# Twenty unread products on TensorE in two load waits of a hybrid attention and retention layer

## What was changed

TensorE runs twelve products between the third and the fourth condition block, ahead of the wait for the fourth block's load, and eight more behind the fourth block, ahead of the wait for the query weights. Each multiplies the same 128 x 128 piece of `scG` with 512 columns of `scG` into bank 4. No engine reads the result; the first query chunk later starts anew in that bank. Both calls first wait for `scG`.

```diff
+        def unread_products(count):
+            e.wait_ge(v_step, 3)
+            e.wait_ge(v_scG, 1)
+            for _ in range(count):
+                e.matmul(bank(4), scG[:, 0, :], scG[:, 0:4, :], start=True, stop=True)
+
         e.wait_ge(v_scT, 1)
         for g in range(4):
+            if g == 3:
+                unread_products(12)
             e.wait_ge(d_wa[g], 16)
             for jj in range(4):
                 for kc in range(8):
                     ins = e.matmul(bank(g, jj * 18, jj * 18 + 18), stage[g][:, kc, jj * 128:(jj + 1) * 128], scT[:, kc, :],
                                    start=kc == 0, stop=kc == 7)
             ins.then_inc(t_cond, 1)
+        unread_products(8)
```

## What the kernel has to compute

```python
cond = silu(c) @ w_ada + b_ada                 # shift, scale, gate
h = x * (1 + scale) + shift
z = h @ w_in                                   # q_a k_a v_a g_a q_r k_r v_r g_r
# group A: sliding-window attention (window 128, sinks), times silu(g_a)
# group B: retention in chunks of 128, group norm, times silu(g_r)
y = concat(A, B) @ w_out
x = LayerNorm(alpha * x + gate * y)
```

## The kernel as it stood

| what | value |
|---|---|
| time, median of 3 | 697.75 us (697.65 to 699.54) |
| profiled execution | 697.67 us, span of its slowest core (core 1) 696.1 us |
| spans of all cores | 688.7 to 696.1 us |
| TensorE busy | 610.7 us (88%) |
| VectorE, ScalarE, GpSimd busy | 532.9, 342.5, 344.4 us |
| TensorE busy in 0 to 40 us of core 1 | 3.42 us |
| DMA share in 0 to 40 us, 40 to 56, 56 to 70 | 0.94, 1.05, 1.01 |

### One profiled run, no edit

One profiled execution on the slowest core, in us unless ns is written; L12 is line 12 of the kernel. 1 busy time (PEld: TensorE's weight loads), 2 busy tenths in 40 slices (PEclk: granted clock), 3 DMA queues, 4 the chain that ended last, 5 costly groups with the idle time before them and its releaser, 6 DMA issues.

```text
span 696.1 us, 14083 instructions; the slowest of 8 cores (688.7 to 696.1 us)
## 1 busy us (share of the span) xinstructions
PE 610.7 (88%) x4180; PEld 305.4 (44%) x4180; DVE 532.9 (77%) x1428; ACT 342.5 (49%) x558; POOL 344.4 (49%) x228
## 2 busy tenths in 40 slices
PE   0159898989989999999998898999999999999962
PEld 0124354434445445554454444444545554555431
DVE  1012985698979988999977588886988998799987
ACT  0023375735446644555575347555654665455441
POOL 4010532267685556556663065553644564456654
PEclk9999999999999999999999899999999999999997
DMA  8999999735679343227456854632733232322222
GB/s 152 203 181 183 224 172 272 191 104 155 162 170 149 107 106 91 71 83 235 144 121 226 275 188 117 204 98 53 215 88 99 83 85 84 85 84 84 90 71 106
DMA packets 68546, 97.68 MB, mean 140 GB/s; under 512 B 44056, under 2 KB 50392, under 8 KB 66040
## 3 DMA queue, kind: packets, MB, share of 16 engines
q1 hardware_dynamic: 61480, 81.58, 41.0%
q0 software_dynamic: 6992, 15.21, 14.2%
HBM read 79.99 MB, written 24.38 MB: 150 GB/s over the span
## 4 chain that ended last, share of the span: by engine, by line
PE 64%; DVE 14%; DMA 7%; issue 7%; ACT 5%; POOL 2%; DVEq 1%; POOLq 0%; another core or an unknown queue 0%; SPq 0%; ACTq 0%
PE ps L368 30%; PE ps L424 10%; PE ps L387 8%; DMA wsb_q<-w_q 6%; PE ps L404 4%; PE ps L456 2%; PE ps L412 2%; DVE rc L1143 2%; DVE rA L1105 1%; DVE scr L1124 1%; DMA xT_s<-srT 1%; PE ps L492 1%; DVE Sst L1281 1%; DVE Eb L1203 1%; ACT qaT L827 1%
## 5 line engine op out<-in xcount | busy, mean ns | idle before, releaser
L424 PE MATMUL ps<-wog,mixT 128*128 128x512 bf16 x528 | 121.1, 382 | 2.8 <-ACT mixT L884 1.5
L1433 POOL TENSOR_TENSOR ot<-ot,lnw_bc 128x1024 f32<-128x1024 f32 x30 | 71.1, 2371 | 94.4 <-ACT ot L871 82.9
L1453 POOL TENSOR_TENSOR qkr<-rA,rB 128x1024 bf16<-128x1024 f32 x29 | 73.3, 2526 | 19.6 <-DVE rB L1113 16.1
L424 PEld LDWEIGHTS ps<-wog,mixT 128*128 128x128 bf16 x528 | 51.6, 99 | 66.1 <-issue 6.4
L1435 POOL TENSOR_TENSOR ot<-ot,lnb_bc 128x1024 f32<-128x1024 f32 x30 | 71.2, 2374 | 4.6 <-DVE scr L1134 0.4
L1441 POOL TENSOR_TENSOR scr<-scr,smalls_s 128x1 f32<-128x1 f32 x33 | 21.1, 640 | 104.5 <-DVE scr L1179 104.5
L863 ACT ACTIVATE mixed<-rc,scr 128x128 bf16<-128x128 f32 x116 | 37.1, 390 | 61.8 <-POOL scr L1447 61.8
L387 PE MATMUL ps<-hT,wsb_q 128*128 128x512 bf16 x224 | 56.5, 401 | 6.6 <-ACT hT L812 2.7
L368 PE MATMUL ps<-wsb_ga,hT 128*128 128x512 bf16 x232 | 56.0, 385 | 3.5 <-DVE sld L1158 3.1
L368 PE MATMUL ps<-wsb_qr,hT 128*128 128x512 bf16 x232 | 56.4, 387 | 0.0
L368 PE MATMUL ps<-wsb_vr,hT 128*128 128x512 bf16 x232 | 55.8, 384 | 0.0
(11 more groups left out here) (203 smaller groups left out, 1208.6 us busy)
## 6 DMA issues: line engine op xcount, KB each, us to landing
xT_s<-xT SPq DMA_DIRECT2D x8, 2048.0 KB, 10.7
xt<-xp SPq DMA_DIRECT2D x32, 512.0 KB, 4.8
yp<-ot SPq DMA_DIRECT2D x29, 512.0 KB, 2.7
tabt<-tabs SPq DMA_DIRECT2D x29, 128.0 KB, 4.0
wog<-wada POOLq DMA_DIRECT2D x3, 1024.0 KB, 23.5
sld<-wada POOLq DMA_DIRECT2D x2, 1024.0 KB, 42.7
sld<-srT SPq DMA_DIRECT2D x8, 256.0 KB, 5.9
xT_s<-srT SPq DMA_DIRECT2D x8, 256.0 KB, 4.7
```

What stands on the lines that cost most here:

```text
L424: ins = e.matmul(bank(bk + nh), mixT[:, u % 2, kc, :], wog[:, kc, nh * 512:(nh + 1) * 512], start=kc == 0, stop=kc == 7)
L1433: e.tensor_tensor(o, o, lnw_bc[:], ALU.mult).then_inc(p_lnw, 1)
L1453: e.tensor_tensor(qkr(u).rearrange("p h d -> p (h d)"), rA[:], rB[:], ALU.add).then_inc(p_qk, 1)
```

## A guess before measuring

The prediction took the kernel to be bound by its loads where the change acts. It summed 697.75 us, minus 0 for the faster queries, plus 0.3 for a slow ga start, to about 698.0 us, range 695.8 to 699.9.

## On the chip

The edit hardly moved the run time (+0.42%).

The changed kernel took 701.21 us (median of 10 runs) against 697.89 us for the kernel before, a ratio of 1.0042 with a 95% interval of 1.0024 to 1.0059: slower by 1.7 to 4.1 us. The forecast was 698.0 us, with a range of 695.8 to 699.9.

A forecast was written before the change was run, and what follows sets the result against it.

The forecast's parts named there:

- That the gain would be worth nothing: Query products on TensorE: up to 2.2 us faster, but the wait for ga weights takes it all; share 0.
- That the twenty products would fit their waits: Before the queries: twelve take 5.2 us inside 5.75; eight end by 44.1 us at the latest, absorbed by the ga wait.
- The slow start of the ga group, counted as 0.3 us: First ga group: a longer wait makes a slow start likelier on every core; 1.6 us on the path, counted 0.3.
- Being slower by over 0.3%: Whole kernel: the changed kernel's time more than 0.3% above the kernel before; chance 0.17.

## Review

### Why the prediction was wrong

**The main cause.** In the changed kernel TensorE waited longer for the gate weights ahead of its first ga group (the first eight products with these weights): 3.4 to 4.7 us instead of 1.1 to 2.9. At the end of that wait, or up to 0.7 us behind it, its clock fell from 2.4 to 1.2 GHz (granted clock 0.88 or 0.76 over 56 to 70 us on seven of eight cores, against one of eight before), and the group, which is on the path, took 2.9 to 3.6 us instead of 1.89. With fourteen more unread products in just that wait, the clock stayed at 1.00 on all cores and the kernel took 697.0 us against 696.86, ratio 1.0000 (0.9981 to 1.0020). With no unread product at all, but less va work ahead of the wait, seven of eight cores fell and the kernel was slower, ratio 1.0050 (1.0016 to 1.0084). So the fall in the wait before ga is shown as a cause, by removing it and by bringing it about in another way. It is not the only one: with the first twelve of the twenty products alone the wait stayed short, no core fell, and the kernel still lost 0.1 to 0.4%. The Trainium skill describes the mechanism on its page "TensorE: Matmul & The Clock Gate", section "HAM oscillation — how this bites in real kernels": a wait for a load between groups of products can send the clock down, and the next group starts cold. The trace agrees, with 3.55 us for eight products behind a 3.76 us wait and 1.89 us behind 1.53.

**What lengthened the wait.** Only about half of it is the change's doing in the profiled executions. On the mean of the eight cores the wait grew by 1.7 us; 0.8 us of it came from the queries, which ended sooner, and 0.9 us from weights that landed later. Of these 0.9 us, 0.5 stood already at the third condition block, before the first unread product ran, so about half of the late landing is no effect of the unread products. For the other half this is open. The earlier end of the queries came back in other executions: 51.1 to 51.9 us on the mean of the cores in the four other executions with the eight products behind the fourth block, against 52.1 before.

**That the gain would be worth nothing.** Right in its result. The prediction said that up to 2.2 us could be had on the queries, and that the wait for ga, on core 1, would swallow them and become up to 3.7 us long. The queries of core 1 went from 9.53 to 7.81 us; at full pace they take 7.07 (core 4 of the changed kernel), so 2.5 us was to be had. Nothing of it reached the end. But the 3.76 us that the wait measured met the 3.7 by luck: on core 1 the queries ended only 0.14 us sooner, and 2.1 us of the wait's growth is the later landing of the ga weights.

**That the twenty products would fit their waits.** Right in effect. The twelve took 3.8 to 5.2 us and the eight 1.9 to 2.9; on core 1 the eight ended at 45.03 us, past the 44.1 that the prediction gave as the latest, because the fourth condition block had landed 1.8 us later than before (41.34 against 39.58). The queries started at 44.82 us, which the wait behind took up.

**The slow start of the ga group, counted as 0.3 us.** This step failed. The prediction said that a longer wait before ga makes a slow first group likelier, at 1.6 us on the path, and counted 0.3 us of it. The mechanism was right and so was its price for one core (it measured 1.5 us on the mean of the seven cores, 3.4 against 1.89, where a product missing from two of the records is added). Its weight was wrong twice. First in how often: "likelier" was priced as an exception, where it became the rule, seven cores of eight in the changed kernel and all eight when it was run again. Second in what it costs at the end: from core 3, which had it before and was still not the last core, 692.7 against 696.1 us, the prediction concluded that it mostly disappears. That comparison shows nothing of the kind. The two cores differed in other stretches too: of these two, core 1 alone was below full clock in 300 to 400 us (0.97 against 1.00). Counted in full for a kernel whose every core has it, the term is about 1.5 us and the forecast would have been near 699.3 us.

**The rest.** The slow group in full does not make the 2.9 us (0.0042 x 697.9) by itself, though the interval begins at 1.7. The granted clock over the whole span, averaged over all cores of the compared executions, was 0.9800 in the changed kernel and 0.9840 with the filled wait. The two have the same twenty products up to there, so they can be compared: 0.0040 of 695 us are about 2.8 us less of granted clock, of which the stretch from 56 to 70 us makes up 1.7 in the profiled executions. The other 1.1 us lie in other falls, whose places differ between executions. That the filled wait took the whole loss away says that they hang together within its interval of 0.2%. How, stays open.

The kernel before (0.9848, on the chip of the filled wait) can't be compared in this way without care, because its trace reads 1.00 also where its first queries ran slow, as shown in the last section, while a kernel with unread products ahead has such stretches marked as falls. In the changed kernel this makes up 0.4 us on the mean (two cores). With the twelve alone it makes up 3.2 us of clock in 40 to 50 us on the mean of the cores, while the queries ran at nearly the pace of the kernel before (9.3 us against 9.0). So the low mean of that kernel, 0.980, is for the most part no loss against the kernel before, and does not explain its ratio of 1.0023, which stays open.

**The range.** It ended at 699.9 and the time was 701.2. Being slower by over 0.3% had a chance of 0.17, although the prediction itself held a term of 1.6 us on the path and counted the gain as nothing. That term in full, 699.3 us, would still have been inside the range, so the time lies outside by what the paragraph before leaves open.

### What to carry to other kernels

Keeping TensorE busy ahead of a stage pays only if the stage behind is not itself waiting for a load; else the time is moved into the next wait, and a longer wait can drop the clock just where the work becomes critical. Before such a growth of a wait is put down to the change, look at the loads ahead of the change in the same two traces: here half of it was weights that landed later. If unread products are used to hold the clock, they belong in the last wait before the critical work (here before the ga group), and each wait of the chain has to be looked at again after one of them is filled. When a rare slow case is seen on one core in eight, ask what the change does to the number of cores that have it, and price it in full: one core that carried it without being last proves nothing.

### What the runs showed of the hardware that was not expected

A granted clock of 1.00 in the profile does not mean full speed early in the kernel, until TensorE's pace has first risen. One-microsecond stretches of TensorE on core 1 of the kernel before (busy us, instructions that touch the stretch, granted clock, DMA share, GB/s):

```profile
45.20:46.20 1.00, 1.00 (x4) 1.00 1.08 200
...
50.20:51.20 1.00, 1.00 (x6) 1.00 0.99 171
```

Both read 1.00, but fewer products touch the first than the second (4 against 6), and all 32 queries took 9.53 us where 32 at full pace took 7.07 (core 4 of the changed kernel). The early stretch therefore ran slow without a mark. Where dense products came first, such a stretch is marked: with fourteen unread products added between the first and second condition block, from 14.84 us, core 1 reads 0.50 over 22 to 39 us, where the changed kernel, with as much work in that stretch, reads 1.00 (the changed kernel first). Mean clocks of two kernels are thus not comparable if one of them has dense work earlier.

```profile
core 1: us, PE busy (x), PEclk, DMA share, GB/s
22.00:39.00 17.00, 5.87 (x74) 1.00 1.01 183
...
core 1: us, PE busy (x), PEclk, DMA share, GB/s
22.00:39.00 17.00, 5.68 (x74) 0.50 1.01 184
```

The page "TensorE: Matmul & The Clock Gate" of the Trainium skill, section "What's actually happening", calls the throttled state the default one, which activity releases; the trace agrees, as the twelve products of the changed kernel, the first dense work of the kernel, took 3.8 to 5.2 us and the eight behind them 1.89 us on most cores.

TensorE's clock also fell with the twelve alone, between them and the queries: it ran the 32 small products of the fourth block for 1.00 us at 40.33, waited 2.39 us before them and 1.94 us behind them, and the granted clock was 0.57 over 40 to 48 us.
